# Encoder layer with hierarchical experts: each chunk's turn in the convolution and attention stage reordered

**Profile.** The page is one execution under the profiler, slowest core; times in us unless marked ns, Lnnn a source line. Parts: engine busy times, 40 slices in busy tenths (PEclk is TensorE's granted clock), DMA queues, the critical chain, the costliest instruction groups (busy, mean ns, idle before and its releaser), DMA issues.

```text
span 1837.2 us, 22966 instructions
## 1 busy us (share of the span) xinstructions
PE 1571.5 (86%) x7449; PEld 1286.6 (70%) x7450; DVE 1353.4 (74%) x1813; ACT 845.9 (46%) x1460; POOL 403.9 (22%) x350
## 2 busy tenths in 40 slices
PE   3884996899889987795699999999999999999940
PEld 2663765777777765674588888888888877888830
DVE  4898988998899888645799467647563988475937
ACT  4225424432543321511677345536453776355735
POOL 1422313300330000100032121212212232222228
PEclk7996988999999998697799999999999999999975
DMA  8682734353435330228399759957876999669966
GB/s 279 198 306 104 282 108 149 136 217 117 172 145 187 130 111 35 92 69 312 116 338 333 230 174 327 320 171 229 299 236 200 369 377 369 193 206 324 363 198 258
DMA packets 149150, 403.19 MB, mean 219 GB/s; under 512 B 17823, under 2 KB 28097, under 8 KB 139872
## 3 DMA queue, kind: packets, MB, share of 16 engines
q1 hardware_dynamic: 134944, 351.02, 52.0%
q0 software_dynamic: 14144, 51.39, 11.7%
HBM read 324.79 MB, written 77.60 MB: 219 GB/s over the span
## 4 chain that ended last, share of the span: by engine, by line
PE 68%; DVE 18%; ACT 5%; DMA 4%; issue 3%; POOL 3%; SPq 0%; ACTq 0%; DVEq 0%; POOLq 0%; PEldq 0%
DVE big L1894 11%; PE bank L845 10%; PE bank L1285 9%; PE bank L1287 9%; PE bank L1286 9%; PE bank L1301 4%; PE bank L1302 4%; PE bank L1300 4%; DMA arena<-in_w_dram 2%; PE bank L923 2%; PE bank L924 2%; PE bank L925 2%; PE bank L1266 2%; PE bank L939 2%; ACT bank L1348 1%
## 5 line engine op out<-in xcount | busy, mean ns | idle before, releaser
L1894 DVE SCALAR_TENSOR_TENSOR big<-big,cols 128x512 f32<-128x512 f32 x480 | 385.0, 855 | 3.1
L2364 DVE TENSOR_TENSOR rest<-arena,high 128x1024 fp32r<-128x1024 f32 x256 | 300.6, 1220 | 51.4 <-ACT high L1709 51.2
L1285 PE MATMUL bank<-high,xeh 128*128 128x512 f32 x768 | 306.1, 399 | 10.6 <-DVE xel L2383 10.6
L845 PE MATMUL bank<-xTh,ring 128*128 128x512 f32 x896 | 292.9, 402 | 14.1 <-DVE big L1866 10.0
L1287 PE MATMUL bank<-high,xel 128*128 128x512 f32 x768 | 302.1, 393 | 0.0
L1286 PE MATMUL bank<-rest,xeh 128*128 128x512 f32 x768 | 301.3, 392 | 0.0
L1709 ACT CAST high<-arena 128x1024 fp32r<-128x1024 f32 x256 | 253.6, 1051 | 43.0 <-DMA arena<-in_w_dram 28.9
L845 PEld LDWEIGHTS bank<-xTh,ring 128*128 128x128 f32 x896 | 172.3, 192 | 57.0 <-DVE big L1866 10.9
L845 PE MATMUL bank<-xTl,ring 128*128 128x512 f32 x448 | 177.6, 396 | 0.0
L1285 PEld LDWEIGHTS bank<-high,xeh 128*128 128x128 f32 x768 | 145.7, 190 | 41.1 <-issue 10.1
L1287 PEld LDWEIGHTS bank<-high,xel 128*128 128x128 f32 x768 | 145.5, 189 | 31.5
(11 more groups left out here) (240 smaller groups left out, 2625.6 us busy)
## 6 DMA issues: line engine op xcount, KB each, us to landing
arena<-in_w_dram SPq DMA_DIRECT2D x96, 2048.0 KB, 14.8
ring<-wi_d SPq DMA_DIRECT2D x42, 1024.0 KB, 6.4
wi_d<-ring SPq DMA_DIRECT2D x14, 1024.0 KB, 7.7
ringw<-wo_d SPq DMA_DIRECT2D x12, 1024.0 KB, 4.7
res_d<-big SPq DMA_DIRECT2D x16, 512.0 KB, 3.1
arena<-res_d SPq DMA_DIRECT2D x16, 512.0 KB, 5.6
x_d<-arena SPq DMA_DIRECT2D x16, 512.0 KB, 2.9
sum_d<-arena SPq DMA_DIRECT2D x16, 512.0 KB, 5.0
```

The source lines that it names most:

```text
L845: m = pe.matmul(dst, w[:, a, :], b_[:, k, :], start=(k == 0 and j == 0), stop=(k == KD - 1 and j == 2))
L1285: pe.matmul(dst[:, :], xeh[:, k, :], wh13[s][w][:, k, :], start=(k == 0), stop=False)
L1894: m = dve.scalar_tensor_tensor(mix[c % 2][:, ct, :], u[:, ct, k:k + T], w, mix[c % 2][:, ct, :], ALU.mult, ALU.add)
L2364: dve.tensor_tensor(wl[s][w][:, k2, :], we[s][w][:, k2, :], f32(wh13[s][w][:, k2, :]), ALU.subtract)\
```

**Old kernel.**

| what | before |
|---|---|
| time, median of 3 runs | 1839.08 us |
| the profiled execution's own time, and its span | 1838.88 us, 1837.2 us |
| TensorE busy (matmul) over the span | 1571.5 us (86%) |
| VectorE busy | 1353.4 us (74%) |
| ScalarE busy | 845.9 us (46%) |
| convolution steps on VectorE (L1894), 480 | 385.0 us, mean 855 ns |
| first maximum of the turns of chunks 2 and 3 starts (VectorE L1917) | 487.09, 672.80 us |
| last convolution step of the last chunk starts | 727.62 us |
| first `ln2` of the last turn, from its statistics to the next evacuation | 688.58 to 693.33 us |

**Task.**

```python
x = layer_norm(x, ln_in_g, ln_in_b)
proj = x @ w_in[l] + b_in[l]                       # 1024 -> 1792
a, gt, q, k, v = split(proj)                       # conv value, conv gate, 8 q heads, 2 kv heads
u = a * sigmoid(gt)
u = depthwise_causal_conv(u, w_dw, width=31)       # 512 channels
conv_out = silu(layer_norm(u, ln_conv_g, ln_conv_b))
attn_out = swa_gqa_sinks(q, k, v, sinks)           # blocks of 64 queries see 128 keys, with a sink
mix = concat([conv_out, attn_out]) @ w_out + b_out
x = layer_norm(ALPHA * x + mix, ln_mix_g, ln_mix_b)
ffn = hier_moe(x, ...)                             # 32 experts, 2 for each row
x = layer_norm(ALPHA * x + ffn, ln_ffn_g, ln_ffn_b)
```

**Change tried.** Only the order of work within the turns changes, on TensorE, ScalarE and VectorE; the amount of work is the same. `xT_rest` can now also be called for one of its two halves. In the core of the diff, `c` is the chunk:

```diff
@@ TensorE, last_period (order after the change, from scores(c, 3) on)
                 scores(c, 3)
-                router(c - 1, 0)
                 pe.wait_ge(S["o_evac"], 8 * (c - 1) + 3)
                 out_half(c - 1, 6)
                 attend(c, 2)
-                pe.wait_ge(S["lg_ready"], 4 * (c - 1) + 1)
+                pe.wait_ge(S["crs_ready"], c)
+                pe.wait_ge(S["lg_ready"], 4 * (c - 1))
                 conv_mean(c)
                 p_transposes(c, 3)
...
                 scores(c, 5)
                 pe.wait_ge(S["cv_sum"], c + 1)
-                x2_transposes(c - 1, 1)
-                router(c - 1, 1)
+                x2_transposes(c - 1, 0)
+                router(c - 1, 0)
                 attend(c, 4)
                 conv_broadcast(c)
                 p_transposes(c, 5)
 
                 scores(c, 6)
                 pe.wait_ge(S["crs_ready"], c + 1)
+                pe.wait_ge(S["lg_ready"], 4 * (c - 1) + 1)
+                x2_transposes(c - 1, 1)
+                router(c - 1, 1)
+                attend(c, 5)
                 pe.wait_ge(S["lg_ready"], 4 * (c - 1) + 2)
                 x2_transposes(c - 1, 2)
                 router(c - 1, 2)
-                attend(c, 5)
                 p_transposes(c, 6)
@@ ScalarE, middle_period
                 v_evac(c)
+                xT_evac(c + 1, 0)
                 exps(c, 0)
-                xT_evac(c + 1, 0)
                 xT_evac(c + 1, 1)
+                ln1_norm(c + 1, 2)
                 pT_evac(c, 0)
 
                 exps(c, 1)
-                ln1_norm(c + 1, 2)
                 o_evac(c, 0)
@@ ScalarE, last_period
                 exps(c, 5)
-                x2T_evac(c - 1, 1)
-                logits_evac(c - 1, 1)
+                x2T_evac(c - 1, 0)
+                logits_evac(c - 1, 0)
                 o_evac(c, 4)
                 crs_evac(c)
                 pT_evac(c, 5)
 
                 exps(c, 6)
+                x2T_evac(c - 1, 1)
+                logits_evac(c - 1, 1)
+                o_evac(c, 5)
                 x2T_evac(c - 1, 2)
                 logits_evac(c - 1, 2)
-                o_evac(c, 5)
                 pT_evac(c, 6)
                 silu(c)
@@ VectorE, first_period (the steps before it end at 50, not 56)
                 softmax_max(0, 0)
-                conv_taps(0, 56, 60)
+                xT_rest(1, 0, 0, 1)
+                conv_taps(0, 50, 53)
+                xT_rest(1, 0, 1, 2)
+                ln1(1, 2)
                 softmax_norm(0, 0)
-                xT_rest(1, 0)
-                conv_taps(0, 60, 62)
-                xT_rest(1, 1)
-                ln1(1, 2)
+                conv_taps(0, 53, 55)
+                xT_rest(1, 1, 0, 1)
+                conv_taps(0, 55, 57)
+                xT_rest(1, 1, 1, 2)
...
+                conv_taps(1, 18, 30)
                 mixa_low(0, 2)
-                conv_taps(1, 18, 26)
                 mixa_low(0, 3)
-                conv_taps(1, 26, 32)
+                conv_taps(1, 30, 34)
                 conv_scale(0)
-                conv_taps(1, 32, 38)
+                conv_taps(1, 34, 40)
                 ln1(2, 0)
+                conv_taps(1, 40, 45)
                 mix_low(0)
                 ln1(2, 1)
-                conv_taps(1, 38, 54)
+                conv_taps(1, 45, 54)
@@ VectorE, middle_period
                 softmax_max(c, 0)
                 out_evac(c - 1, 0)
+                xT_rest(c + 1, 0)
+                ln1(c + 1, 2)
                 softmax_norm(c, 0)
-                xT_rest(c + 1, 0)
                 out_evac(c - 1, 1)
-                xT_rest(c + 1, 1)
-                conv_taps(c, 54, 60)
+                conv_taps(c, 54, 56)
+                xT_rest(c + 1, 1, 0, 1)
+                conv_taps(c, 56, 58)
+                xT_rest(c + 1, 1, 1, 2)
 
                 softmax_max(c, 1)
-                ln1(c + 1, 2)
+                conv_taps(c, 58, 60)
                 softmax_norm(c, 1)
...
                 softmax_norm(c, 7)
+                conv_taps(c + 1, 8, 14)
                 glu(c + 1, 2)
-                conv_taps(c + 1, 8, 14)
+                conv_taps(c + 1, 14, 18)
                 glu(c + 1, 3)
                 conv_var(c)
-                conv_taps(c + 1, 14, 16)
+                conv_taps(c + 1, 18, 20)
                 conv_diag(c)
-                conv_taps(c + 1, 16, 26)
+                conv_taps(c + 1, 20, 35)
                 mixa_low(c, 3)
                 conv_scale(c)
-                conv_taps(c + 1, 26, 34)
+                conv_taps(c + 1, 35, 43)
                 if c + 2 < NCH:
                     ln1(c + 2, 0)
+                    conv_taps(c + 1, 43, 48)
                     mix_low(c)
                     ln1(c + 2, 1)
-                    conv_taps(c + 1, 34, 54)
+                    conv_taps(c + 1, 48, 54)
                 else:
+                    conv_taps(c + 1, 43, 52)
                     mix_low(c)
-                    conv_taps(c + 1, 34, 70)
+                    conv_taps(c + 1, 52, 70)
@@ VectorE, last_period
                 softmax_norm(c, 1)
                 out_evac(c - 1, 2)
-                ln2(c - 1, 0)
+                conv_taps(c, 83, 86)
                 out_evac(c - 1, 3)
...
                 softmax_norm(c, 3)
-                conv_end(c, 102)
-                out_evac(c - 1, 6)
+                conv_end(c, 105)
+                ln2(c - 1, 0)
...
                 softmax_norm(c, 4)
                 ln2(c - 1, 1)
-                out_evac(c - 1, 7)
                 conv_var(c)
...
                 mixa_low(c, 1)
+                out_evac(c - 1, 6)
+                out_evac(c - 1, 7)
+                mix_low(c)
                 ln2(c - 1, 3)
-                mix_low(c)
```

More of the change, by code:

```diff
@@ L964, in first_period @@
                 x_transposes(1, 0)
+                p_transposes(0, 0)
                 pe.wait_ge(S["xT_ready"], 10)
                 x_transposes(1, 1)
-                p_transposes(0, 0)
                 scores(0, 1)
@@ L1123, in last_period @@
                 out_half(c - 1, 1)
+                pe.wait_ge(S["v_ready"], c + 1)
+                out_half(c - 1, 2)
                 p_transposes(c, 0)
                 scores(c, 1)
-                pe.wait_ge(S["v_ready"], c + 1)
-                out_half(c - 1, 2)
+                out_half(c - 1, 3)
                 attend(c, 0)
-                out_half(c - 1, 3)
+                pe.wait_ge(S["o_evac"], 8 * (c - 1) + 1)
+                out_half(c - 1, 4)
                 p_transposes(c, 1)
                 scores(c, 2)
-                pe.wait_ge(S["o_evac"], 8 * (c - 1) + 1)
-                out_half(c - 1, 4)
-                attend(c, 1)
                 pe.wait_ge(S["o_evac"], 8 * (c - 1) + 2)
                 out_half(c - 1, 5)
-                pe.wait_ge(S["crs_ready"], c)
-                pe.wait_ge(S["lg_ready"], 4 * (c - 1))
-                x2_transposes(c - 1, 0)
+                attend(c, 1)
                 p_transposes(c, 2)
                 scores(c, 3)
-                router(c - 1, 0)
                 pe.wait_ge(S["o_evac"], 8 * (c - 1) + 3)
@@ L1475, in first_period @@
                 v_evac(0)
+                xT_evac(1, 0)
                 exps(0, 0)
-                xT_evac(1, 0)
+                pT_evac(0, 0)
                 xT_evac(1, 1)
-                pT_evac(0, 0)
+                ln1_norm(1, 2)
                 exps(0, 1)
-                ln1_norm(1, 2)
                 o_evac(0, 0)
@@ L1621, in last_period @@
                 mixa_high(c, 0)
-                x2T_evac(c - 1, 0)
                 pT_evac(c, 2)
                 exps(c, 3)
-                logits_evac(c - 1, 0)
                 o_evac(c, 2)
@@ L1831, in ln1, with xT_rest @@
                 dve.tensor_scalar(t, t, mv[:, 0, 0:1], rs[:, 0:1], ALU.subtract, ALU.mult).then_inc(S["ln1_done"], 1)
-            def xT_rest(c, j):
-                for h in range(2):
+            def xT_rest(c, j, h0=0, h1=2):
+                for h in range(h0, h1):
                     dve.wait_ge(S["xh_ready"], 2 * (4 * c + j) + h + 1)
@@ L1993, in first_period @@
                 softmax_norm(0, 1)
-                conv_taps(0, 62, 64)
-                xT_rest(1, 2)
-                conv_taps(0, 64, 67)
+                conv_taps(0, 57, 60)
+                xT_rest(1, 2, 0, 1)
+                conv_taps(0, 60, 62)
+                xT_rest(1, 2, 1, 2)
+                conv_taps(0, 62, 67)
                 softmax_max(0, 2)
@@ L2194, in last_period @@
                 out_evac(c - 1, 2)
-                ln2(c - 1, 0)
+                conv_taps(c, 83, 86)
                 out_evac(c - 1, 3)
                 softmax_max(c, 2)
-                conv_taps(c, 83, 87)
+                conv_taps(c, 86, 90)
                 softmax_norm(c, 2)
                 out_evac(c - 1, 4)
-                conv_taps(c, 87, 98)
+                conv_taps(c, 90, 101)
                 out_evac(c - 1, 5)
                 softmax_max(c, 3)
-                conv_taps(c, 98, 102)
```

(7 more changed lines are left out.)

**Outcome.** Change in run time: -0.35%.

| kernel | median us | lowest to highest | ratio to before, 95% interval |
|---|---|---|---|
| before (19 runs) | 1839.39 | 1837.32 to 1843.16 | |
| after (19 runs) | 1831.86 | 1827.49 to 1840.01 | 0.9965 [0.9955, 0.9975] |

The kernel is faster, but the time lies outside the stated range of 1798 to 1826 us. The profiled execution took 1829.21 us, with a span of 1827.5 us.

A forecast was written before the change was run, and what follows sets the result against it. The prediction took the kernel, up to 830 us, as bound by turns, with TensorE standing at the seams while VectorE runs convolution steps. Gains of 16 + 5 + 7 = 28 us gave 1811 us, range 1798 to 1826 us.

The forecast's parts named there:

- The 14 and 18 convolution steps fit into VectorE's waits for ScalarE: Before the seams: 14 steps of a middle turn, 9.4 us, and 18 of the last, 12.1 us, fit VectorE's 11.67 us waits.
- the first maximum comes up to 5 us earlier: Seam of chunk 2: the convolution block's end and the maximum behind it come earlier, until late scores limit it at 5 us.
- Most of the 12.45 us for which TensorE stands at the seam of chunk 2 comes back, 8 us for each middle turn: In the 40 us around that seam TensorE stands 12.45 us; most returns, about 8 us for each of two middle turns.
- The first turn fills similar gaps, 5 us: In the first turn the change fills gaps like those of the middle turns, for about 5 us.
- The last turn, 8 + 4.75 - 6 = 7 us: Last turn: steps bring about 8 us, ln2 off the path 4.75 us, an added router pass costs about 6; gain about 7.
- The LayerNorm taken out ahead of the convolution's own LayerNorm: Last turn: ln2, 4.75 us, leaves the path ahead of conv_mean, for which TensorE stands waiting.
- The added router pass: Last turn, ahead of silu: two router passes follow each other; the added one, with transposes and evacuations, costs about 6 us.
- The stated way to the other side, 1851 us: Late exponentials in every seam, a delayed last output projection and returning VectorE waits give about 1851 us; chance of slower 0.06.

**Why the prediction was wrong.**

**The main cause.** The change moved the first LayerNorm of the next chunk's third tile ahead of the softmax division of the first block on VectorE. The rows of that tile arrive by DMA 12 to 13 us after the turn's first maximum, so VectorE waited 6.67, 8.8 and 8.02 us in the first three turns, and the division and TensorE's transposes behind it waited too (8.98 us on TensorE in the third of them). With that operation alone put back in the three turns, the kernel took 1809.57 us instead of 1831.86 us: 22 us, and the forecast of 1811 us was missed by 21. Added alone to another version (1821.92 us), in two turns, it made it 1832.36 us.

**The 14 and 18 convolution steps fit into VectorE's waits for ScalarE, and the first maximum comes up to 5 us earlier: right in outcome, and only in part for the reason given.** The waits around the end of turn 2 shrank from 3.66, 3.84 and 4.17 us, 11.67 us for 12.1 us of steps, to 0.74, 0.52 and nothing. The first maximum of turn 2 came at 481.75 instead of 487.09 us, held by the scores; 1.7 us of that were there at the eighth maximum of the turn before. (The first and the eighth of a turn's block maxima on VectorE mark here where a turn starts and ends; the seam lies between the eighth and the next first.) The moved steps by themselves give 1821.92 us, 17.6 us less than before. But the last two steps ahead of that maximum ran beside GpSimd before the change:

```profile
481.50 5.67 DVE L1894 SCALAR_TENSOR_TENSOR big<-big,cols 128x512 f32<-128x512 f32 x2
483.89 2.73 POOL L686 TENSOR_TENSOR big<-big 128x1024 f32<-128x1024 f32 x1
```

After it, and with the steps moved alone, they take 1.41 us, done before GpSimd's operations begin. So up to 4.3 us of what this seam gained came from getting out of GpSimd's way, which the prediction did not count; the gain of 5 us was partly luck.

**Most of the 12.45 us for which TensorE stands at the seam of chunk 2 comes back, 8 us for each middle turn: this step failed.** TensorE still stood 11.01 us. From first maximum to first maximum the two middle turns became 180.14 - 179.31 = 0.8 and 185.71 - 180.92 = 4.8 us shorter, 5.6 us where 16 were forecast. The prediction took the 12.45 us as one block held up by convolution steps, and the reordered head of the turn as free of new waits. The trace before shows two waits, both of them behind the first maximum, for the low part of the transposed rows and for the third tile's LayerNorm:

```profile
495.98 1.97 PE L827 MATMUL bank<-ident,big 128*128 128x128 f32 x8 [7.37 <-DVE xTl L1838]
511.38 1.94 PE L827 MATMUL bank<-ident,big 128*128 128x128 f32 x8 [5.08 <-ACT big L1412]
```

With the convolution steps moved alone, 3.33 + 4.77 = 8.10 us were left, so they gave back 4.4 us. The second wait was not theirs to give. The prediction did not name the LayerNorm behind it, though the change moves it, and never asked when its input lands. The trace before had the queue issue the load of that tile 7.5 us after the first maximum at 487.09 us, behind the stores of two residuals from GpSimd, and VectorE reached its LayerNorm so late that the wait did not show:

```profile
494.62 3.69 SPq L427 DMA_DIRECT2D big<-in_x_dram  x2
506.90 1.28 DVE L1812 BATCH_NORM_STATS2 bst<-big 128x6 f32<-128x512 f32 x2
```

With the LayerNorm put back TensorE stood 1.69 + 3.08 + 0.35 = 5.12 us, and the two middle turns were 7.7 and 9.5 us shorter than before: the forecast of 8 us each fits the change without that one move.

**The first turn fills similar gaps, 5 us: near in number, by luck.** The turn started 6.0 us earlier (131.32 instead of 137.32 us), reached its eighth maximum 5.9 us later (244.57 instead of 238.66 us), and the seam behind it was 10.4 us shorter, so 4.5 us were left at the next turn's first maximum. With the LayerNorm alone put back the eighth maximum came at 237.63 us; with the whole old head of the first turn at 238.29 us, and that kernel took 1824.66 us, 7.2 us less than the change. A smaller loss is that convolution steps now ran beside GpSimd's 128x1024 operations: three took 6.26 us, where three take 2.0 us elsewhere. By the Trainium skill's page "SBUF — State Buffer", section "Who interferes with whom", a VectorE instruction with two SBUF inputs contends with a GpSimd instruction that reads SBUF. The trace agrees, with single steps of up to 2.8 us there against 0.67 us. Both the step and the GpSimd operations are of that kind.

**The last turn, 8 + 4.75 - 6 = 7 us: the total was near, two of its terms were not.** From the eighth maximum of turn 2 to the last LayerNorm the change gained (843.89 - 607.22) - (836.48 - 605.25) = 5.4 us. The seam gave 65.58 - 57.42 = 8.2 us, as forecast, and the turn behind it lost 2.7 us. The LayerNorm taken out ahead of the convolution's own LayerNorm (`conv_mean`), 4.75 us, brought nothing: `conv_mean` started 57.95 us behind the turn's first maximum, against 57.03 us with the old last turn put back, because VectorE now waited 5.70 us for the third block's scores:

```profile
688.36 0.69 DVE L1917 TENSOR_REDUCE mx<-bank 128x4 f32<-128x512 f32 x1 [5.70 <-PE bank L889]
```

That wait is made by the change too. On TensorE it puts one more half of the output projection, 5.66 us, ahead of these scores, which start 687.27 - 662.67 = 24.60 us behind the first maximum instead of 677.96 - 658.94 = 19.02 us. The sum had no term for it. The added router pass cost less than 6 us: with the first of the two passes at the lower clock (3.59 us, and 1.98 us for the second) ScalarE reached silu 747.99 - 736.56 = 11.43 us after the block's exponentials, with a single pass at that clock (3.63 us) 758.52 - 750.41 = 8.11 us, so 3.3 us. With the whole old last turn the kernel took 1830.35 us, the same within the intervals.

**The stated way to the other side, 1851 us: it did not come.** It had the removed waits come back behind exponentials that end late. They did end later, 7.5 us behind the first maximum instead of 2.8 us (turn 2). But the version with the LayerNorm put back keeps that order, and there TensorE waited only 1.69 us behind them and the kernel took 1809.57 us. The 8.98 us came from the DMA.

The three turns lost by that LayerNorm, 5.1 + 6.9 + 7.9 = 19.9 us in the traces, nearly make up the 22 us of the medians. The trace without it gave 7.6 us back in the last seam and the last turn; why is open. The executions scatter by 7 us in one kernel and 12.5 us in the other, and the moves at the head of the turn (the transposed rows ahead of the exponentials and of the division) were not run by themselves.

**What to carry to other kernels.**

Filling an engine's idle time is safe with work whose inputs are in place, as convolution steps are: here that gave 17.6 us. Before an operation is moved ahead on an in-order engine, look up when each of its inputs lands, the DMA's above all, not when the old order asked for it: a wait that lateness had hidden appears once the operation is early, and everything behind it waits too. Then ask what holds the input. Here it was the load's place in the queue, behind a store that it does not need; moving the load was not tried. When a bundle of moves brings less than the sum, put back one at a time; here the place of one operation held three quarters of the 30 us that the bundle could give.

**What the runs showed that was not expected.**

- One LayerNorm's place on VectorE was worth 22 us of 1832. All other parts of the change together brought 12 us beyond the moved steps (1821.92 to 1809.57 us).
- A 128x512 convolution step took 0.67 us by itself and on average 6.26 / 3 = 2.09 us beside GpSimd's 128x1024 operations of 2.67 and 2.79 us. Idle time of VectorE while GpSimd works is worth less than it looks.
- The same router pass on TensorE took 3.63 us in one trace and 2.10 us in another at the same point of the last turn. The granted clock is what differs: 0.90 in the change, 0.50, its lower level of 1.2 GHz, with the old last turn put back (the two rows below). A pass that came alone took 1.98 us as well, in the change at 743.09 us. So a difference of 1 or 2 us between two traces of this stage can be the clock, not the order:

```profile
753.40:755.60 2.20, 2.12 (x18) 2.06 (x20) 2.17 (x5) 0.02 (x1) 0.00 (x0) 0.90 0.99 398
751.50:755.20 3.70, 3.66 (x18) 3.59 (x20) 3.47 (x8) 0.00 (x0) 0.47 (x1) 0.50 0.26 101
```
